# Layer norm and input projection in one block, with the norm's gain in the weights, and a residual made from x while mixing

### What is the reference?

```python
h = layer_norm(x, ln0_g, ln0_b)                 # (2048, 1024)
proj = jnp.matmul(h, w_in[l])                   # (1024, 3072)
cb, cc, cx, q, k, v = jnp.split(proj, ...)
conv_out = cb * causal_short_conv(cc * cx, conv_w[l])
attn_out = stick_breaking_attention(q, k, v)
mixed = jnp.concatenate([rms_norm(conv_out, g_conv[l]), rms_norm(attn_out, g_attn[l])], axis=-1)
mix = jnp.matmul(mixed, w_out[l])
h = layer_norm(DEEPNORM_ALPHA * h + mix, ln_mix_g[l], ln_mix_b[l])
...
```

### What was edited?

norm_input and project become norm_project. x arrives tile by tile in a ring of eight rows; each tile is centred and scaled (no gain, no shift) and transposed. The gain multiplies the rows of w_in as they are split. The shift times w_in is a bias per output column: GpSimd multiplies and folds the raw weights, one TensorE matmul against ones sums them, and the evictions of the projection add the bias. Chunk 0's matmuls run in pieces of six between the transposes. h is no longer stored. mix loads x in place of h, applies the kept token scale and offset on ScalarE, and gain and shift on GpSimd, one tile ahead, in a ring of four rows; the factor ALPHA moves into the RMS scale and the norm's epsilon.

The core of the diff (semaphores, buffer views and the evictions with the added bias are left out):

```diff
+def norm_project(nc, const, x, ln_cols, w_in, conv_w, token_scale, token_offset, qk_dram, v_dram, mixed_dram):
...
+    RING = 8
+    PAIRS = TILES // 2
+    PIECES = 4
...
+        shifted_w = m.sb("p_shifted_w", [P, KC, P])
+
+        region = m.sb("p_region", [P, RING * D + 2050])
+        rows = [region[:, i * D:(i + 1) * D] for i in range(RING)]
...
+            for chunk in range(TG):
+                attn("q", chunk, chunk % 2, chunk // 2 + 1)
...
                 def load(col, chunk, parity):
-                    pool.wait_ge(w_lo_ready, chunk + 1)
+                    if not (isinstance(chunk, int) and chunk < 2):
+                        pool.wait_ge(w_lo_ready, chunk + 1)
+                        pool.wait_ge(shift_ready, chunk - 1)
                     pool.dma_start(w_raw[parity][:], w_in[:, bass.ds(col, P)].rearrange("(k p) c -> p k c", p=P)
                                    ).then_inc(w_landed[parity], 16)
 
-                walk(pool, lambda kind, chunk, parity, use: load(attn_cols + chunk * P, chunk, parity),
-                     lambda piece, part, chunk, parity, use: load(part * D_CONV + piece * P, chunk, parity))
-                load(attn_cols, n_chunks, 0)
+                def weigh(chunk, parity, use):
+
+                    pool.wait_ge(w_landed[parity], 16 * use)
+                    if not first(chunk):
+                        pool.wait_ge(bias_summed, chunk)
+                    pool.tensor_tensor(shifted_w[:], w_raw[parity][:], cols[:, 1, :].unsqueeze(2).to_broadcast([P, KC, P]),
+                                       ALU.mult).then_inc(shift_step, 1)
+                    for n, size in enumerate((KC // 2, KC // 4, KC // 8)):
+                        pool.wait_ge(shift_step, 3 * chunk + n + 1)
...
+                def step(col, chunk, parity, use):
+                    load(col, chunk, parity)
+                    if not first(chunk):
+                        weigh(chunk - 1, 1 - parity, use - 1 + parity)
+
+                load(attn_cols, 0, 0)
...
+                def attn(kind, chunk, parity, use):
+                    if not first(chunk):
+                        step(attn_cols + chunk * P, chunk, parity, use)
...
+                def split(chunk, parity, use, gain):
                     act.wait_ge(w_landed[parity], 16 * use)
                     act.wait_ge(projected, TG * chunk + TG)
-                    act.copy(w_hi[parity][:], w_raw[parity][:]).then_inc(w_hi_ready, 1)
+                    for k in range(KC):
+                        piece = act.activation(w_hi[parity][:, k, :], w_raw[parity][:, k, :], ACT.Copy,
+                                               scale=gain[:, k:k + 1])
+                    piece.then_inc(w_hi_ready, 1)
...
+                def keep_bias(kind, chunk):
+                    act.wait_ge(bias_summed, chunk + 1)
+                    act.sem_inc(passed, 1)
+                    act.activation(bias[:, bass.ds(chunk, 1)], bias_ps, ACT.Copy, scale=SCALE if kind == "q" else 1.0
+                                   ).then_inc(bias_ready, 1)
...
+                def square_root(pair):
+                    both = slice(2 * pair, 2 * pair + 2)
+                    act.wait_ge(moments_ready, 2 * pair + 2)
+                    act.activation(token_scale[:, both], moments[:, both, 1], ACT.Sqrt, bias=eps[:]).then_inc(std_ready, 1)
+
+                def normalise(t):
+                    act.wait_ge(offset_ready, t // 2 + 1)
+                    act.activation(rows[t % RING], rows[t % RING], ACT.Identity, scale=token_scale[:, t:t + 1],
+                                   bias=token_offset[:, t:t + 1]).then_inc(scaled, 1)
+
+                def high_part(t):
+                    act.wait_ge(transposed, t + 1)
+                    act.copy(h_tr_hi[:, :, t * P:(t + 1) * P], tr_ps[t % 2][:]).then_inc(hi_ready, 1)
+
+                act.wait_ge(query_gain_ready, 1)
+                split(0, 0, 1, query_gain)
+                act.wait_ge(eps_ready, 1)
+                for slot in range(PAIRS + 1):
+                    if slot:
+                        high_part(2 * slot - 2)
+                        high_part(2 * slot - 1)
+                    if slot < PAIRS:
+                        square_root(slot)
+                        normalise(2 * slot)
+                        normalise(2 * slot + 1)
+                split(1, 1, 1, query_gain)
 
                 def attn(kind, chunk, parity, use):
...
                         b = tg % 2
                         if tg == 1:
...
+                def split(chunk, parity, gain):
+                    dve.wait_ge(w_hi_ready, chunk + 1)
+                    for k in range(KC):
+                        piece = dve.scalar_tensor_tensor(w_lo[parity][:, k, :], w_raw[parity][:, k, :], gain[:, k:k + 1],
+                                                         w_hi[parity][:, k, :].bitcast(F32), ALU.mult, ALU.subtract)
+                    piece.then_inc(w_lo_ready, 1)
...
+                def moments_of(pair):
+                    for t in (2 * pair, 2 * pair + 1):
+                        dve.wait_ge(x_in[t], 16)
+                        if t >= 2:
+                            dve.wait_ge(moments_ready, t - 1)
+                        for half in range(2):
+                            dve.bn_stats(stats[t % 2][:, half, :], rows[t % RING][:, half * BANK:(half + 1) * BANK]
+                                         ).then_inc(half_stats, 1)
+                    for t in (2 * pair, 2 * pair + 1):
+                        dve.wait_ge(half_stats, 2 * t + 2)
+                        dve.bn_aggr(moments[:, t, :], stats[t % 2][:]).then_inc(moments_ready, 1)
+
+                def centre(pair):
+                    both = slice(2 * pair, 2 * pair + 2)
+                    dve.wait_ge(std_ready, pair + 1)
+                    dve.reciprocal(token_scale[:, both], token_scale[:, both]).then_inc(rstd_ready, 1)
+                    dve.wait_ge(rstd_ready, pair + 1)
+                    dve.scalar_tensor_tensor(token_offset[:, both], moments[:, both, 0], -1.0, token_scale[:, both],
+                                             ALU.mult, ALU.mult).then_inc(offset_ready, 1)
+
+                def low_part(t):
+                    dve.wait_ge(hi_ready, t + 1)
+                    dve.tensor_tensor(h_tr_lo[:, :, t * P:(t + 1) * P], tr_ps[t % 2][:],
+                                      h_tr_hi[:, :, t * P:(t + 1) * P].bitcast(F32), ALU.subtract).then_inc(lo_ready, 1)
+
+                split(0, 0, query_gain)
+                for slot in range(PAIRS + 1):
+                    if slot < PAIRS:
+                        moments_of(slot)
+                    if slot:
+                        low_part(2 * slot - 2)
+                    if slot < PAIRS:
...
+                def some(chunk, parity, tg, part, parts):
+                    terms = [(k, w, h) for k in range(KC) for w, h in
+                             ((w_hi, h_tr_hi), (w_hi, h_tr_lo), (w_lo, h_tr_hi))]
+                    share = len(terms) // parts
+                    for n in range(part * share, (part + 1) * share):
+                        k, w, h = terms[n]
+                        last = pe.matmul(proj_ps[tg][:], w[parity][:, k, :], h[:, k, tg * BANK:(tg + 1) * BANK],
+                                         start=n == 0, stop=n == len(terms) - 1)
+                    return last
+
...
-                    last.then_inc(projected, 1)
+                    some(chunk, parity, tg, 0, 1).then_inc(projected, 1)
...
+                def sum_bias(chunk):
+                    pe.wait_ge(shift_ready, chunk + 1)
+                    if not first(chunk):
+                        pe.wait_ge(bias_ready, chunk)
+                    pe.matmul(bias_ps, shifted_w[:, 0, :], ones[:], start=True, stop=True).then_inc(bias_summed, 1)
...
+                def first_piece(n):
+                    tg, part = n // PIECES, n % PIECES
+                    if part == 0:
+                        pe.wait_ge(lo_ready, TG * (tg + 1))
+                    mm = some(0, 0, tg, part, PIECES)
+                    if part == PIECES - 1:
+                        mm.then_inc(projected, 1)
+
+                pe.wait_ge(id_ready, 1)
+                for t in range(TILES):
+                    pe.wait_ge(scaled, t + 1)
+                    if t >= 2:
+                        pe.wait_ge(lo_ready, t - 1)
+                    for k in range(KC):
+                        last = pe.transpose(tr_ps[t % 2][:, k, :], rows[t % RING][:, k * P:(k + 1) * P], ident[:])
+                    last.then_inc(transposed, 1)
+                    if t == TG:
+                        pe.wait_ge(w_lo_ready, 3)
+                    if t > TG:
+                        first_piece(t - TG - 1)
+                pe.wait_ge(ones_ready, 1)
+                for n in range(TILES - TG - 1, TG * PIECES):
+                    if n == PIECES * (TG - 1):
+                        pe.wait_ge(lo_ready, TILES)
+                        sum_bias(0)
+                    first_piece(n)
+
```

(113 more changed lines are left out.)

168 lines of the change are left out of this document (106 added, 62 removed).

### What did one profiled run look like?

One profiled execution on the slowest core, in us unless ns is written; L12 is line 12 of the kernel. 1 busy time (PEld: TensorE's weight loads), 2 busy tenths in 40 slices (PEclk: granted clock), 3 DMA queues, 4 the chain that ended last, 5 costly groups with the idle time before them and its releaser, 6 DMA issues. The chain is left out here.

```text
span 2510.9 us, 34593 instructions
## 1 busy us (share of the span) xinstructions
PE 2197.4 (88%) x12044; PEld 1882.7 (75%) x12045; DVE 1457.7 (58%) x1757; ACT 1162.9 (46%) x1392; POOL 667.8 (27%) x615
## 2 busy tenths in 40 slices
PE   2599999999599999999799938999999999999960
PEld 2488888888477777877588737888888888888850
DVE  7511222222388887887666565566466686675428
ACT  3211110000388888887443304556456575565423
POOL 4200000000266666665011101212122122122115
PEclk9899999999899999999899957999999999999985
DMA  5333331110723222330444356878778898997536
GB/s 226 109 117 118 117 109 47 37 38 29 209 59 76 67 69 66 76 76 9 130 143 151 117 184 208 288 257 270 248 240 300 290 377 295 335 328 219 156 91 244
DMA packets 172945, 409.64 MB, mean 163 GB/s; under 512 B 9665, under 2 KB 42433, under 8 KB 168769
## 3 DMA queue, kind: packets, MB, share of 16 engines
q1 hardware_dynamic: 153536, 341.89, 39.6%
q0 software_dynamic: 17712, 64.50, 10.4%
q10 hardware_dynamic: 1616, 2.23, 0.3%
HBM read 315.25 MB, written 93.32 MB: 163 GB/s over the span
## 5 line engine op out<-in xcount | busy, mean ns | idle before, releaser
L479 PE MATMUL p_proj_ps<-h_tr,p_w_hi 128*128 128x512 f32 x1536 | 475.9, 391 | 11.7 <-DVE p_w_lo L363 11.7
L1477 DVE TENSOR_TENSOR e_w_lo<-w_raw,e_w_hi 128x1024 fp32r<-128x1024 f32 x384 | 446.3, 1217 | 47.7 <-ACT e_w_hi L1441 46.6
L634 POOL TENSOR_TENSOR a_share<-a_share,a_left 128x512 f32<-128x512 f32 (+2 forms) x320 | 331.7, 1041 | 208.9 <-DVE a_left L699 199.5
L1441 ACT CAST e_w_hi<-w_raw 128x2048 fp32r<-128x2048 f32 x192 | 355.8, 1906 | 39.1 <-DMA w_raw<-w_down_in 39.1
L479 PEld LDWEIGHTS p_proj_ps<-h_tr,p_w_hi 128*128 128x128 f32 x1536 | 288.5, 189 | 71.7 <-issue 12.2
L479 PE MATMUL p_proj_ps<-h_tr,p_w_lo 128*128 128x512 f32 x768 | 299.9, 390 | 0.0
L1535 PE MATMUL e_half_ps<-e_w_hi,e_tok_tr 128*128 128x256 f32 x1536 | 280.3, 281 | 0.0
L1535 PE MATMUL e_gate_ps<-e_w_hi,e_tok_tr 128*128 128x512 f32 x768 | 250.5, 397 | 7.0 <-DVE e_tok_tr L1482 7.0
L699 DVE TENSOR_TENSOR_SCAN a_left<-a_keep,a_left,a_zero_ps 128x513 f32<-128x513 f32 x192 | 239.8, 1269 | 26.5 <-ACT a_keep L680 26.5
L1535 PE MATMUL e_out_ps<-e_w_hi,e_hid_tr 128*128 128x512 f32 x768 | 252.9, 400 | 0.0
L1535 PEld LDWEIGHTS e_half_ps<-e_w_hi,e_tok_tr 128*128 128x128 f32 x1536 | 239.0, 188 | 2.2
(11 more groups left out here) (220 smaller groups left out, 3841.3 us busy)
## 6 DMA issues: line engine op xcount, KB each, us to landing
w_raw<-w_gate_in SPq DMA_DIRECT2D x32, 2048.0 KB, 13.0
w_raw<-w_up_in SPq DMA_DIRECT2D x32, 2048.0 KB, 13.9
w_raw<-w_down_in SPq DMA_DIRECT2D x32, 2048.0 KB, 13.9
qk_scratch<-p_qk_out SPq DMA_DIRECT2D x32, 512.0 KB, 2.9
p_w_raw<-w_in_in POOLq DMA_DIRECT2D x25, 512.0 KB, 4.7
n_rows<-x_in SPq DMA_DIRECT2D x4, 2048.0 KB, 16.8
h_scratch<-n_rows SPq DMA_DIRECT2D x16, 512.0 KB, 2.6
v_scratch<-p_v_out SPq DMA_DIRECT2D x32, 256.0 KB, 2.7
```

The lines of the kernel that those rows point to most:

```text
L479: last = pe.matmul(proj_ps[tg][:], w[parity][:, k, :], h[:, k, tg * BANK:(tg + 1) * BANK], start=n == 0, stop=n == len(terms) - 1)
L634: pool.tensor_tensor(share_now, share_now, left[n % E_BUFS][:, i, after], ALU.mult).then_inc(weighted, 1)
L1441: act.copy(part(hi[w], h), part(raw[w][buffer], h)).then_inc(hi_ready[w], 1)
L1477: dve.tensor_tensor(quarter(lo[w], q), quarter(raw[w][0 if w == down else parity], q), quarter(hi[w], q).bitcast(F32), ALU.subtract).then_ ...
```

### How long did it take before?

| | |
|---|---|
| median of 3 runs | 2512.84 us (2510.78 to 2514.22) |
| profiled execution | 2512.46 us, span 2510.9 us |
| TensorE busy (matmul) | 2197.4 us, 88% |
| VectorE busy | 1457.7 us, 58% |
| ScalarE busy | 1162.9 us, 46% |
| GpSimd busy | 667.8 us, 27% |
| projection matmuls, first and last start | 105.0 and 640.3 us |
| tiles of mix, first and last transposes start | 1237.2 and 1447.0 us |

### What was expected?

The prediction took TensorE to be mostly waiting at the front and continuous from the projection on. 42 us saved there, minus 9 for the bias and 2 for mixing, gave 31 us: 2482 us, between 2470 and 2500.

### What happened to the run time?

Faster: a run takes 1.7% less time than it did.

The changed kernel takes 2471.22 us (median of 4 runs, 2469.88 to 2472.79) against 2512.84 us before (3 runs); the ratio is 0.9834, with a 95% interval of 0.9822 to 0.9847. A fourth run of the kernel before fell in a slow state, at 2728.71 us, and is left out of the comparison. The change makes the kernel 42 us faster. The forecast was 2482 us, 31 us faster, in a range of 2470 to 2500. The profiled execution took 2469.88 us, span 2467.7 us.

The account below looks back on a forecast made before the run.

Parts of the forecast that it names:

- 42 us won at the front: Norm and start of projection: chunk 0 of the weights ends near 86 us, where before it ended near 128 us.
- the cycle of a pair of tiles: New norm loop on the front: about 8.2 us per pair of tiles with two pieces, 6.2 us for first pairs without.
- The five pieces left over: Chunk 0's matmul pieces left after the last transposes, which end near 79 us: they end near 86 us.
- the 11.67 us gap: TensorE's wait before the first projection matmul in the old kernel, as chunk 0's weights are loaded and split only then.
- start of the first normalise: Front of the new block: the first normalise comes at about 19 us, after the weight load and split.
- The term for the bias: Projection: 24 bias sums on TensorE, 0.25 us each and up to 0.5 us, give back 6 to 12 us.
- Mixing: Mixing stage: GpSimd's two further passes per tile hide, the residual one tile ahead gains nothing; 2 us allowed.
- The way to the other side: Lock step in two buffers and GpSimd slowing VectorE: TensorE waits 2 us per chunk, 48 us, kernel 2530 us; slower 0.04.

### Why was the prediction right in its direction and its range, and 11 us short in its size?

**The main cause.** The front was a stretch in which TensorE mostly waited, and the projection behind it is a stretch in which TensorE hardly ever stops. The change lets the second weight chunk start at 79.1 us in place of 129.3 us, 50.2 us earlier, and every later stage moves with it: the last projection matmul starts 43.7 us earlier and the kernel ends 42 us earlier. The prediction said this, with 42 us won at the front, 9 us given back by the bias and 2 us by mixing. Measured were 50.2 us at the front, 6.5 us given back in the projection behind it and about 2 us in mixing (3.6 us in the profiled execution).

**What the 50 us are made of.** The start of the second chunk, as one thing after another is changed:

| kernel | second chunk starts |
|---|---|
| before | 129.3 |
| before, without the gain and shift passes of the norm loop | 111.6 |
| the new block, the first chunk's weights and matmuls all behind the loop | 93.9 |
| the new block, only the first chunk's matmuls behind the loop | 91.7 |
| the changed kernel | 79.1 |

The first step, 17.7 us, is the work that was taken out: VectorE's gain multiply was 28.8 us of its busy time up to 85 us, and the last transpose of the loop came at 75.2 us without it in place of 93.0 us. The second step, another 17.7 us, is mostly a first transpose 8.8 us sooner (9.9 us in place of 18.7 us) and a loop that is 8.5 us shorter. The old loop takes the statistics of four tiles at a time, at which TensorE stood still for about 9 us per quarter; the new one takes them by pairs and starts when one tile has landed. These two kernels differ in more than that (one block in place of two, no store of h), and that the statistics alone make this step was not shown. The early weights are worth 2.2 us, and 1.5 us of the kernel's time. Running the first chunk's matmuls inside the loop is worth 12.7 us: with them put behind it, the kernel took 2484.4 us in place of 2471.2 us, while the last transpose started at 68.6 us and 68.8 us.

**The step that was mis-sized: the cycle of a pair of tiles.** The prediction had 8.2 us for a pair with two pieces of the first chunk in it (a piece is six matmuls), and the measured cycle was 6.3 us; over five and a half such pairs that is 10 us. The last transposes ended at 68.8 us, where the prediction had them end near 79 us. Its own terms (normalise 1.24, two groups of transposes of 1.94, two pieces of 1.4, high part 1.0) make 8.9 us and not 8.2 us, and two of them were wrong. First, only one of the two pieces stands in the cycle. The cycle measured is normalise 1.3 us, transposes 0.85, a piece 1.5, transposes 0.8, and 1.9 us for the high part, the square root and the offset up to the next normalise. The second piece runs beside these last steps, from 56.2 to 57.6 us. Second, 1.94 us for a group of transposes was read in the norm loop before, and here a group holds TensorE for only 0.8 to 0.85 us. Without pieces the cycle was 6.6 us against 6.2 us forecast. The five pieces left over were estimated well, at 7 us: they ran from 70.3 to 77.5 us.

**The step that was right in the sum, but for another reason: the 11.67 us gap.** The prediction began from the wait for the first chunk's weights between the two blocks. The gap is gone, but preparing the weights first holds the statistics back: the first transpose starts at 20.5 us, and at 9.9 us when the weights come last. Both orders reach the first projection matmul within 1.0 us of each other when the pieces come behind the loop. The early weights earn their place since they let the pieces run inside the loop. The prediction's start of the first normalise, 19 us, was measured as 19.13 us, so the sum held although the gap itself was worth little.

**The term for the bias: the right number, with a part that it did not have.** 6 to 12 us were given for 24 sums, 9 us in the total; without the bias the last projection matmul came 9.4 us earlier, and the kernel took 8.8 us less in the one run made. The sums themselves are 0.25 us each, 5.8 us for 23 of them, the low end of the range. The rest, 3.6 us, is mostly GpSimd's products slowing VectorE's splits ahead of the second chunk, at two places at which TensorE waits for VectorE; the prediction did not count it. That the total matched is in part luck.

**Mixing: no gain, as forecast, and a small cost.** TensorE has no new wait but one for the first tile, since GpSimd's three passes per tile fit beside the products. With the new mixing alone on the old front the kernel took 2514.2 us against 2512.4 us, a ratio of 1.0006 whose interval includes no difference. In the traces the first tile costs 2.1 us: GpSimd's two passes for it take 7.8 us beside VectorE's work, and the first addition waits for them. In the changed kernel's profiled execution it is 3.6 us, with 3.4 us at a granted clock of 0.50 right behind that wait. A second part is that the channels' data land later: ScalarE's first square starts 14.1 us after VectorE's last result of attention, in place of 12.5 us, and between 14.1 and 14.8 us in all five traces with the new mixing. Two more gain and shift rows of 512 KB each and more rows of x are loaded at that time; that they are the reason was not tested.

**The way to the other side did not come.** It asked that GpSimd's products hold VectorE and so TensorE back by 2 us in each chunk. A chunk takes 22.0 us in place of 21.8 us, which is the sum alone. From the second chunk on TensorE waits once, for 1.58 us at its start, and 2.7 us in all for the copies of v, where it waited 2.0 us before. An eviction comes only every 5.5 us, and there are four accumulators, so a slower VectorE is hidden.

### What carries over to other kernels?

Time that is won in a stretch in which an engine waits, ahead of one in which it never stops, is won for the whole kernel: look for work of the later stretch whose inputs are complete early, and put it into the waits. When work is pulled to the front, count what it holds back there; here 11.3 us of gap became 10.7 us of later start, and what paid was the work that it made possible inside the loop. When such work is priced, ask for each piece whether it stands between two links of the chain or beside them: here one of two did. A loop that took its statistics four tiles at a time stopped its consumer for about 9 us each time; the loop that takes them by pairs stopped it for at most 3 us.

### What did the runs show of the hardware that was not expected?

Transposes alone are granted the full clock now and then. With the pieces put behind the loop, TensorE does nothing but transposes up to 68.6 us. The record of the clock starts at 36.6 us in that trace and changes between 1.00 and 0.50 several times, and the pace of the transposes changes with it (stretch, its length, TensorE's busy time, granted clock, DMA share, GB/s):

```profile
20.00:37.00 17.00, 10.47 (x48) 1.00 0.41 126
...
59.30:60.20 0.90, 0.90 (x8) 1.00 0.00 0
60.60:62.30 1.70, 1.70 (x8) 0.50 0.00 0
...
65.00:68.60 3.60, 3.25 (x16) 0.50 0.00 0
```
